# A third x buffer and a split LayerNorm in the output phase of a hybrid encoder layer

## The chip, the cores and the metric

The kernel runs on the 8 cores of one Trainium2 chip. Each core computes one of the 8 sequences of the batch (2048 tokens of 1024 features) by itself; nothing is exchanged between cores. The metric is the device time in microseconds of the slowest core.

## The reference, cut to what matters

```python
h = x @ w_in                                  # 1024 -> 4608 columns
qa, ka, va, za, qb, kb, vb, zb, ga, gb = split(h)
ya = windowed_sink_attention(qa, ka, va, sink) * silu(za) @ w_proj_a
yb = blockwise_global_attention(rope(rms(qb)), rope(rms(kb)), vb) * silu(zb) @ w_proj_b
y  = (sigmoid(ga + b0) * ya + sigmoid(gb + b1) * yb) @ w_out
r  = DN_ALPHA * x + y                         # from here on: the output phase
mu, var = mean(r), mean((r - mu)**2)          # over the 1024 features of a token
out = (r - mu) * rsqrt(var + LN_EPS) * g + b
```

## The kernel before, in words

The program is a list of operations, written down in one order by ordinary Python loops. Each operation names an engine, the keys that it reads and the keys that it writes (L51). An operation depends on the last writer of each key that it reads, and, for a key that it writes, on its last writer and on all its readers since; readers that are DMAs are kept in a list of their own (L62, L63), and whoever waits for one of them waits until that DMA has landed (L131). Each engine then runs its own operations strictly in the order in which they were written down, with semaphore waits where a dependency crosses engines. DMAs are issued by SP (the hardware queue) or by POOL; on SP too a DMA waits behind those written down before it.

The phases are the input projection, banded attention A, global attention B, the gated merge (`MT`), and the output phase. A phase change is a tiny DVE memset (`switch`, L267) on a region's key, which waits for all readers of that region.

The output phase has 16 tiles of 128 tokens. For tile t:

- PE: 16 matmuls of `MT` and `WO` into two of the eight PSUM banks (L618 to L621). Four tiles' results fit in PSUM at a time.
- DVE: residual add `r4 = DN_ALPHA * x4 + PSUM` (L626), two `bn_stats` (L632), `bn_aggr` (L634).
- SP: load of x for tile t+2 into the half of `X4` that the residual add has just read (L629, L609).
- ACT: Ln and Exp on one column, which make the inverse standard deviation (L636, L638).
- DVE: a one-column shift, minus mean times that (L639).
- ACT: normalise, an Identity with scale and bias over 1024 columns, in place in `r4` (L643).
- POOL: gain multiply, `o4 = r4 * LNG`, 1024 columns (L650).
- DVE: bias add of columns 0 to 639 back into `r4` (L651); POOL: bias add of columns 640 to 1023 (L652).
- SP: store of `r4` to the output (L654).

`R4` has three buffers (tile t uses number t mod 3), `X4` two, `O4` one. L608 to L644 are `p4_front(t)`, from the matmuls to normalise; L646 to L655 are `p4_back(t)`, from the gain multiply to the store. The order is front(0), then for each t front(t+1), back(t) (L657 to L661). The matmuls, activations and elementwise operations go through helpers, so that the profile shows them under L251 (matmul), L260 (activation) and L263 (elementwise).

Of the kernel before, what the change touches and what calls it, by code (L numbers as in the profile page):

```python
# [8 lines left out]
F32 = mybir.dt.float32  # L9
BF16 = mybir.dt.bfloat16  # L10
F32R = mybir.dt.float32r
AF = mybir.ActivationFunctionType
ALU = mybir.AluOpType
# [160 lines left out]
def build_program(dbg=None):  # L174
    nc = bass.Bass("TRN2", target_bir_lowering=False)
    d_xT = nc.dram_tensor("xT", [DM, SEQ], F32, kind="ExternalInput").ap()
    d_x = nc.dram_tensor("x", [SEQ, DM], F32, kind="ExternalInput").ap()
# [16 lines left out]
    with contextlib.ExitStack() as es:  # L194
        def sb(name, shape, dt):
            return es.enter_context(nc.sbuf_tensor(name, shape, dt))

        XT = sb("XT", [128, 8, SEQ], BF16)
        SZ = sb("SZ", [128, 8, SEQ], BF16)
        QR = sb("QR", [128, 24576], BF16)  # L200
        WROT = sb("WROT", [128, 2, 8, 512], BF16)
        CW = sb("CW", [128, 8192], F32)
        TT = sb("TT", [128, 6144], F32)
        LNG = sb("LNG", [128, DM], F32)
        LNB = sb("LNB", [128, DM], F32)
# [1 line left out]
        ESINK = sb("ESINK", [128, 4], F32)  # L207
        MATS = sb("MATS", [128, 256], F32)
        ONES = sb("ONES", [128, 64], BF16)
        STT = sb("STT", [128, 2, 12], F32)  # L210
        MV = sb("MV", [128, 2, 2], F32)
        SM = sb("SM", [128, 2, 2], F32)
        SCR = sb("SCR", [128, 8], F32)
        TUR = sb("TUR", [128, 2, 512], F32)
        TSQ = sb("TSQ", [128, 2, 512], F32)
# [17 lines left out]
        E2 = [TT[:, 4608 + 512 * i: 4608 + 512 * (i + 1)] for i in range(2)]  # L233
        PTA2 = TT[:, 3072:4608].bitcast(BF16).rearrange("p (s h q) -> p s h q", s=4, h=2)
        G3 = [TT[:, 512 * i: 512 * (i + 1)] for i in range(8)]
        X4 = [TT[:, 1024 * i: 1024 * (i + 1)] for i in range(2)]
        R4 = [TT[:, 2048 + 1024 * i: 2048 + 1024 * (i + 1)] for i in range(3)]
        O4 = [TT[:, 5120:6144]]
        MATSR = sb("MATSR", [128, 256], F32)
        BONES = MATSR[:, 0:128]  # L240
        PERM = MATSR[:, 128:256]
# [1 line left out]
        s = Sched(nc)  # L243
        RG_CW, RG_TT, RG_QR = ("RG", "CW"), ("RG", "TT"), ("RG", "QR")
        RG_PTB = ("RG", "PTB")

        def tsl(n, w=512):
            return slice(n * w, (n + 1) * w)
# [5 lines left out]
        def act(out, in_, func, reads, writes, bias=None, scale=None):  # L254
            kw = {}
            if bias is not None:
                kw["bias"] = bias
            if scale is not None:
                kw["scale"] = scale
            s.op("act", lambda e: e.activation(out=out, in_=in_, func=func, **kw), reads=reads, writes=writes)  # L260

        def tt(eng, out, in0, in1, op, reads, writes):
            s.op(eng, lambda e: e.tensor_tensor(out=out, in0=in0, in1=in1, op=op), reads=reads, writes=writes)  # L263
# [3 lines left out]
        def switch(rg):  # L267
            k = sw_n[0]
            sw_n[0] += 1
            s.op("dve", lambda e: e.memset(SCR[:, k:k + 1], 0.0), writes=[rg])  # L270
# [297 lines left out]
        for pos in range(5, 9):  # L568
            g = WSEQ[pos]
            slot = pos % 2  # L570
            if pos + 1 <= 8:
                load_w(WSEQ[pos + 1], (pos + 1) % 2)
            for oo in range(2):
                o = 2 * (g - 5) + oo
                for n in range(4):
                    inst = p3[0] % 2
                    p3[0] += 1
                    b0 = 4 * inst
                    for kc in range(8):
                        mm(PS[:, b0, :], WROT[:, slot, kc, oo * 128:(oo + 1) * 128], XT[:, kc, tsl(n)],  # L580
                           kc == 0, kc == 7, reads=[("W", slot, kc // 4), ("XT", n, kc // 4)], writes=[("PS", b0)])
                    for kc in range(8):
                        mm(PS[:, b0 + 1, :], WROT[:, slot, kc, 256 + oo * 128:256 + (oo + 1) * 128], XT[:, kc, tsl(n)],
                           kc == 0, kc == 7, reads=[("W", slot, kc // 4), ("XT", n, kc // 4)], writes=[("PS", b0 + 1)])
                    for kc in range(4):
                        mm(PS[:, b0 + 2, :], WPA[:, kc, tsl(o, 128)], SZ[:, kc, tsl(n)], kc == 0, kc == 3,
                           reads=[("WPA",), ("SZ", kc, n), RG_CW], writes=[("PS", b0 + 2)])
                    for kc in range(4):
                        mm(PS[:, b0 + 3, :], WPB[:, kc, tsl(o, 128)], SZ[:, 4 + kc, tsl(n)], kc == 0, kc == 3,
                           reads=[("WPB",), ("SZ", 4 + kc, n), RG_CW], writes=[("PS", b0 + 3)])  # L590
                    g0, g1, t2, t3 = (G3[4 * inst + i] for i in range(4))
                    kk = [("G3", 4 * inst + i) for i in range(4)]
                    act(g0, PS[:, b0, :], AF.Sigmoid, reads=[("PS", b0), ("CV",), RG_TT], writes=[kk[0]],
                        bias=CV[:, o:o + 1], scale=1.0)
                    act(g1, PS[:, b0 + 1, :], AF.Sigmoid, reads=[("PS", b0 + 1), ("CV",), RG_TT], writes=[kk[1]],
                        bias=CV[:, 8 + o:9 + o], scale=1.0)
                    tt("dve", t2, PS[:, b0 + 2, :], g0, ALU.mult, reads=[("PS", b0 + 2), kk[0], RG_TT], writes=[kk[2]])
                    tt("dve", t3, PS[:, b0 + 3, :], g1, ALU.mult, reads=[("PS", b0 + 3), kk[1], RG_TT], writes=[kk[3]])
                    tt("pool", MT[:, o, tsl(n)], t2, t3, ALU.add, reads=[kk[2], kk[3], RG_QR, RG_TT], writes=[("MT", o, n)])
# [4 lines left out]
            return nc  # L604
        switch(RG_TT)

        def load_x(t):
            inst = t % 2  # L608
            s.op("sp", lambda e: e.dma_start(out=X4[inst], in_=d_x[t * 128:(t + 1) * 128, :]),  # L609
                 reads=[RG_TT], writes=[("X4", inst)], dma=True)  # L610

        load_x(0)
        load_x(1)

        def p4_front(t):
            inst = t % 2
            yb0 = (t % 4) * 2
            for h in range(2):  # L618
                for kc in range(8):
                    mm(PS[:, yb0 + h, :], MT[:, kc, tsl(t, 128)], WO[:, kc, tsl(h)], kc == 0, kc == 7,  # L620
                       reads=[("MT", kc, t // 4), ("WO",), RG_CW, RG_QR], writes=[("PS", yb0 + h)])  # L621
            r4, x4 = R4[t % 3], X4[inst]
            kr, kx = ("R4", t % 3), ("X4", inst)
            r4v = r4.rearrange("p (h f) -> p h f", h=2)
            x4v = x4.rearrange("p (h f) -> p h f", h=2)
            s.op("dve", lambda e: e.scalar_tensor_tensor(  # L626
                out=r4v, in0=x4v, scalar=DN_ALPHA, in1=PS[:, yb0:yb0 + 2, :], op0=ALU.mult, op1=ALU.add),
                reads=[kx, ("PS", yb0), ("PS", yb0 + 1), RG_TT], writes=[kr])
            if t + 2 < 16:  # L629
                load_x(t + 2)  # L630
            for h in range(2):
                s.op("dve", (lambda h: lambda e: e.bn_stats(out=STT[:, inst, 6 * h:6 * h + 6], in_=r4[:, tsl(h)]))(h),  # L632
                     reads=[kr], writes=[("STT", inst, h)])
            s.op("dve", lambda e: e.bn_aggr(out=MV[:, inst, :], in_=STT[:, inst, :]),  # L634
                 reads=[("STT", inst, 0), ("STT", inst, 1)], writes=[("MV", inst)])
            act(SM[:, inst, 0:1], MV[:, inst, 1:2], AF.Ln, reads=[("MV", inst)], writes=[("SM0", inst)],  # L636
                bias=LN_EPS, scale=1.0)
            act(SM[:, inst, 0:1], SM[:, inst, 0:1], AF.Exp, reads=[("SM0", inst)], writes=[("SM0", inst)], scale=-0.5)  # L638
            s.op("dve", lambda e: e.scalar_tensor_tensor(  # L639
                out=SM[:, inst, 1:2], in0=MV[:, inst, 0:1], scalar=-1.0, in1=SM[:, inst, 0:1],  # L640
                op0=ALU.mult, op1=ALU.mult),
                reads=[("MV", inst), ("SM0", inst)], writes=[("SM1", inst)])
            act(r4, r4, AF.Identity, reads=[kr, ("SM0", inst), ("SM1", inst)], writes=[kr],  # L643
                bias=SM[:, inst, 1:2], scale=SM[:, inst, 0:1])  # L644

        def p4_back(t):  # L646
            inst = t % 2
            r4, o4 = R4[t % 3], O4[0]
            kr, ko = ("R4", t % 3), ("O4", 0)
            tt("pool", o4, r4, LNG[:], ALU.mult, reads=[kr, ("LNG",), RG_TT], writes=[ko])  # L650
            tt("dve", r4[:, 0:640], o4[:, 0:640], LNB[:, 0:640], ALU.add, reads=[ko, ("LNB",), RG_TT], writes=[kr])  # L651
            tt("pool", r4[:, 640:1024], o4[:, 640:1024], LNB[:, 640:1024], ALU.add, reads=[ko, ("LNB",), RG_TT],  # L652
               writes=[("R4b", t % 3)])
            s.op("sp", lambda e: e.dma_start(out=d_out[t * 128:(t + 1) * 128, :], in_=r4),  # L654
                 reads=[kr, ("R4b", t % 3), RG_TT], dma=True)  # L655

        p4_front(0)  # L657
        for t in range(16):
            if t + 1 < 16:
                p4_front(t + 1)  # L660
            p4_back(t)  # L661

        s.emit(es)
    return nc
# [92 lines left out]
```

How the kernel before makes its waits and increments, by code:

```python
        def run_stream(e, engobj):  # L118
            waited = {}
            def wait(semkey, sem, val):
                if waited.get(semkey, 0) >= val:
                    return
                waited[semkey] = val
                engobj.wait_ge(sem, val)
            for o in streams[e]:
                for d in o.deps:
                    p = ops[d]
                    if p.dma:
                        wait(("d",) + p.dsem, dsems[p.dsem[0]][p.dsem[1]], p.dval)
                    elif self._need_sync(p, o):
                        wait(("e", p.eng), esem[p.eng], p.cnt)
                if o.dma:
                    sem = dsems[o.dsem[0]][o.dsem[1]]
                    if o.dval > 16:
                        wait(("d",) + o.dsem, sem, o.dval - 16)
                    o.fn(engobj).then_inc(sem, 16)
                else:
                    ins = o.fn(engobj)
                    if o.signal:
                        ins.then_inc(esem[e], 1)
            if e in DMA_POOL:
                last = {}
                for o in streams[e]:
                    if o.dma:
                        last[o.dsem] = o.dval
                for k, v in last.items():
                    wait(("d",) + k, dsems[k[0]][k[1]], v)
```

## Time and profile before

| | us |
|---|---|
| median of 3 runs | 812.27 (812.2 to 812.96) |
| the profiled execution | 812.16 |
| its span, first to last instruction (core 7, the slowest) | 810.6 |
| spans of the 8 cores | 805.1 to 810.6 |
| busy PE / DVE / ACT / POOL | 699.7 / 317.9 / 436.7 / 172.5 |
| output phase, from the first x load to the end | 716.1 to 810.6 |

The profile is of one execution. Shares of busy time are means over phases with different limits: PE is busy for 86% of the whole span, but the last eighth of it, the output phase, has a balance of its own, and the change touches that phase. All positions below are microseconds from the start of the span.

### The profile page before, as it was taken

The page shows a single profiled execution, that of the slowest core. Times are in us where ns is not written, and L with a number is a line of the kernel's source. Part 1 is how long each engine was busy: PE and PEld are TensorE (multiplying, and loading weights), DVE is VectorE, ACT ScalarE, POOL GpSimd, SP SyncE. Part 2 cuts the span into 40 slices and gives each one's busy share as a digit, 9 for nine tenths or more (in the row PEclk, how much of TensorE's full clock was granted, in tenths as well). Part 3 has the DMA queues.
Part 4 walks back from the last instruction along what each step waited for, and adds up shares of the span by engine and source line. Part 5 has one row for each costly group of instructions (what it writes and reads, how often), then busy time and mean ns, then how long its engine had stood idle before and what let it go on. Part 6 is the DMA issues. An engine that isn't in the chain of part 4 may idle for free.

```text
span 810.6 us, 12752 instructions; the slowest of 8 cores (805.1 to 810.6 us)
## 1 busy us (share of the span) xinstructions
PE 699.7 (86%) x4208; PEld 286.2 (35%) x4208; DVE 317.9 (39%) x458; ACT 436.7 (54%) x594; POOL 172.5 (21%) x140
## 2 busy tenths in 40 slices
PE   0679999988877668999999999999999999998740
PEld 0234444633235442222222222224444444443210
DVE  0000135556567681332422423324222222238885
ACT  0223203134379798999999999993222222223332
POOL 4000004265630000000000000001232322227665
PEclk9999999999978888999999999999999999999985
DMA  9993303210049200000000000000030300025552
GB/s 207 162 144 52 53 1 53 32 20 2 0 60 166 38 2 1 1 2 2 1 1 1 1 1 1 2 0 2 1 53 1 53 0 1 1 99 206 205 206 115
DMA packets 21647, 39.49 MB, mean 49 GB/s; under 512 B 1232, under 2 KB 14672, under 8 KB 21328
## 3 DMA queue, kind: packets, MB, share of 16 engines
q0 software_dynamic: 16112, 18.61, 16.1%
q1 hardware_dynamic: 5472, 20.07, 7.2%
q8 instruction: 35, 0.57, 0.3%
q14 instruction: 28, 0.23, 0.1%
HBM read 48.91 MB, written 8.39 MB: 71 GB/s over the span
## 4 chain that ended last, share of the span: by engine, by line
PE 66%; DVE 10%; ACT 9%; DMA 6%; issue 5%; POOL 3%; DVEq 0%; ACTq 0%; POOLq 0%; SPq 0%
PE PS L251 66%; DMA XT<-xT 5%; ACT TT L260 4%; ACT CW L260 2%; DVE STT L632 2%; DVE TT L263 2%; DVE TT L626 2%; DVE CW L322 2%; ACT TSQ L260 1%; DVE TUR L326 1%; POOL TT L263 1%; ACT SM L260 1%; DMA TT<-x 1%; POOL XT L277 0%; POOL WROT L283 0%
## 5 line engine op out<-in xcount | busy, mean ns | idle before, releaser
L260 ACT ACTIVATE TT<-PS 128x1024 bf16<-128x1024 f32 (+2 forms) x320 | 281.9, 1057 | 8.8 <-PE PS L251 6.9
L251 PE MATMUL PS<-XT,WROT 128*128 128x512 bf16 x1088 | 247.4, 383 | 31.7 <-DMA XT<-xT 31.7
L251 PEld LDWEIGHTS PS<-XT,WROT 128*128 128x128 bf16 x1088 | 106.9, 99 | 169.1 <-issue 48.2
L251 PE MATMUL PS<-QR 64*128 64x512 bf16 (+2 forms) x640 | 124.1, 383 | 24.9 <-ACT TT L260 23.7
L251 PE MATMUL PS<-TT,QR 128*64 128x512 bf16 (+1 forms) x880 | 133.3, 343 | 2.7 <-DVE TT L263 2.4
L263 POOL TENSOR_TENSOR QR<-TT 128x512 bf16<-128x512 f32 x32 | 40.4, 1263 | 436.7 <-DVE TT L263 436.7
L251 PE MATMUL PS<-TT,ONES 128*64 128x512 bf16 (+1 forms) x880 | 126.2, 328 | 0.0
L432 DVE RECIPROCAL TT<-PS 128x512 f32<-128x512 f32 x16 | 53.7, 3358 | 164.2 <-PE PS L251 164.2
L263 DVE TENSOR_TENSOR TT<-PS,TT 128x512 f32<-128x512 f32 (+1 forms) x112 | 68.9, 616 | 124.6 <-PE PS L251 118.2
L260 ACT ACTIVATE TT<-PS,CV 128x512 f32<-128x512 f32 x64 | 43.9, 689 | 114.4 <-PE PS L251 114.4
L251 PEld LDWEIGHTS PS<-QR 64*128 64x128 bf16 x640 | 38.9, 93 | 146.1 <-issue 145.1
L251 PEld LDWEIGHTS PS<-TT,QR 128*64 128x64 bf16 x880 | 47.7, 116 | 70.0 <-issue 69.7
L251 PE MATMUL PS<-CW,QR 128*128 128x512 bf16 x256 | 56.7, 379 | 11.6 <-DVE TT L626 11.6
L251 PE MATMUL PS<-SZ,CW 128*128 128x512 bf16 x256 | 60.5, 379 | 0.0
L355 DVE CAST QR<-PS 128x512 bf16<-128x512 f32 x16 | 11.1, 692 | 103.1 <-PE PS L251 103.1
L251 PEld LDWEIGHTS PS<-TT,ONES 128*64 128x64 bf16 x880 | 49.8, 120 | 0.0
L263 POOL TENSOR_TENSOR TT<-TT,LNG 128x1024 f32<-128x1024 f32 x16 | 37.6, 2348 | 34.4 <-ACT TT L260 34.2
L260 ACT ACTIVATE SZ<-PS 128x512 bf16<-128x512 f32 x32 | 19.1, 598 | 40.7 <-PE PS L251 40.7
L251 PEld LDWEIGHTS PS<-CW,QR 128*128 128x128 bf16 x256 | 24.4, 97 | 43.6 <-issue 15.3
L260 ACT ACTIVATE CW<-PS 128x512 f32<-128x512 f32 x20 | 12.0, 598 | 51.7 <-PE PS L251 40.9
L263 DVE TENSOR_TENSOR TT<-TT 128x768 bf16<-128x768 bf16 (+1 forms) x64 | 33.6, 540 | 10.6 <-ACT TT L260 8.3
L283 POOL DMA_DIRECT2D WROT<-win x18 | 13.8, 773 | 103.9 <-PE PS L251 102.7
(43 smaller groups left out, 431.6 us busy)
## 6 DMA issues: line engine op xcount, KB each, us to landing
WROT<-win POOLq DMA_DIRECT2D x18, 512.0 KB, 9.8
TT<-x SPq DMA_DIRECT2D x16, 512.0 KB, 3.7
out<-TT SPq DMA_DIRECT2D x16, 512.0 KB, 2.8
XT<-xT POOLq DMA_DIRECT2D x8, 512.0 KB, 33.7
CW<-wo POOLq DMA_DIRECT2D x1, 2048.0 KB, 29.3
CW<-cos SPq DMA_DIRECT2D x1, 1024.0 KB, 8.6
CW<-sin SPq DMA_DIRECT2D x1, 1024.0 KB, 11.7
CW<-wpa POOLq DMA_DIRECT2D x1, 1024.0 KB, 11.4
```

The source lines that it names most:

```text
L251: s.op("pe", lambda e: e.matmul(out, lhsT=lhsT, rhs=rhs, start=start, stop=stop), reads=reads, writes=writes)
L260: s.op("act", lambda e: e.activation(out=out, in_=in_, func=func, **kw), reads=reads, writes=writes)
L263: s.op(eng, lambda e: e.tensor_tensor(out=out, in0=in0, in1=in1, op=op), reads=reads, writes=writes)
L283: s.op("pool", (lambda hf: lambda e: e.dma_start(out=WROT[:, slot, 4 * hf:4 * hf + 4, :], in_=d_win_v[:, 4 * hf:4 * hf + 4, g * 512:(g + 1 ...
L322: s.op("dve", lambda e: e.tensor_scalar_mul(out=tu, in0=pb, scalar1=CV[:, gcol:gcol + 1]), reads=[("PS", bank), ("CV",), RG_CW, ksq], writ ...
L326: s.op("dve", lambda e: e.tensor_copy(out=tur, in_=tu), reads=[ku], writes=[kur])
L355: s.op("dve", lambda e: e.tensor_copy(out=dst, in_=pb), reads=[("PS", bank), RG_QR], writes=[("QA", c, n)])
L432: s.op("dve", lambda e: e.reciprocal(out=e0, in_=PS[:, db, :]), reads=[("PS", db), RG_TT], writes=k0)
L626: s.op("dve", lambda e: e.scalar_tensor_tensor(out=r4v, in0=x4v, scalar=DN_ALPHA, in1=PS[:, yb0:yb0 + 2, :], op0=ALU.mult, op1=ALU.add), r ...
L632: s.op("dve", (lambda h: lambda e: e.bn_stats(out=STT[:, inst, 6 * h:6 * h + 6], in_=r4[:, tsl(h)]))(h), reads=[kr], writes=[("STT", inst, ...
```

## The change

The front and back of a tile become four pieces. A is the front up to Exp; B is the shift and normalise; C1 is the gain multiply; C2 is the two bias adds and the store. The loop issues, for each t, A(t+1), B(t), C1(t) and then C2 of the tile before, t-1. `X4` gets a third buffer, in the place that `O4` had, and x is loaded three tiles ahead; `O4` gets two buffers in the place of the projection weights `WPA`, which the merge phase has read by then, with one more `switch` to guard it. The small statistics tiles get a third buffer. `R4` keeps its three.

```diff
-        X4 = [TT[:, 1024 * i: 1024 * (i + 1)] for i in range(2)]
+        X4 = [TT[:, 0:1024], TT[:, 1024:2048], TT[:, 5120:6144]]
         R4 = [TT[:, 2048 + 1024 * i: 2048 + 1024 * (i + 1)] for i in range(3)]
-        O4 = [TT[:, 5120:6144]]
+        O4 = [CW[:, 0:1024], CW[:, 1024:2048]]
...
+        switch(RG_CWA)
+
         def load_x(t):
-            inst = t % 2
+            i3 = t % 3
...
         load_x(0)
         load_x(1)
+        load_x(2)
...
+        def p4_A(t):
...  (matmuls, residual add, load_x(t + 3), bn_stats, bn_aggr, Ln, Exp)
+        def p4_B(t):
+            i3 = t % 3
+            r4, kr = R4[i3], ("R4", i3)
             s.op("dve", lambda e: e.scalar_tensor_tensor(
-                out=SM[:, inst, 1:2], in0=MV[:, inst, 0:1], scalar=-1.0, in1=SM[:, inst, 0:1],
+                out=SM[:, i3, 1:2], in0=MV[:, i3, 0:1], scalar=-1.0, in1=SM[:, i3, 0:1],
                 op0=ALU.mult, op1=ALU.mult),
...
+            act(r4, r4, AF.Identity, reads=[kr, ("SM0", i3), ("SM1", i3)], writes=[kr],
+                bias=SM[:, i3, 1:2], scale=SM[:, i3, 0:1])
+
+        def p4_C1(t):
+            i3 = t % 3
+            o4, ko = O4[t % 2], ("O4", t % 2)
+            tt("pool", o4, R4[i3], LNG[:], ALU.mult, reads=[("R4", i3), ("LNG",), RG_TT, RG_CWA], writes=[ko])
+
+        def p4_C2(t):
+            i3 = t % 3
+            r4, kr = R4[i3], ("R4", i3)
+            o4, ko = O4[t % 2], ("O4", t % 2)
+            tt("dve", r4[:, 0:640], o4[:, 0:640], LNB[:, 0:640], ALU.add, reads=[ko, ("LNB",), RG_TT, RG_CWA], writes=[kr])
+            tt("pool", r4[:, 640:1024], o4[:, 640:1024], LNB[:, 640:1024], ALU.add,
+               reads=[ko, ("LNB",), RG_TT, RG_CWA], writes=[("R4b", i3)])
             s.op("sp", lambda e: e.dma_start(out=d_out[t * 128:(t + 1) * 128, :], in_=r4),
-                 reads=[kr, ("R4b", t % 3), RG_TT], dma=True)
-
-        p4_front(0)
+                 reads=[kr, ("R4b", i3), RG_TT], dma=True)
+
+        p4_A(0)
         for t in range(16):
             if t + 1 < 16:
-                p4_front(t + 1)
-            p4_back(t)
+                p4_A(t + 1)
+            p4_B(t)
+            p4_C1(t)
+            if t >= 1:
+                p4_C2(t - 1)
+        p4_C2(15)
```

## Rows read from the trace of the kernel before

**Rows 1.** Busy time by stretch, output phase: stretch, its length, then each engine.
```profile
735.82:791.90 56.08, 34.25 (x153) 14.19 (x151) 46.15 (x67) 18.11 (x34) 36.76 (x22) 0.95 0.59 207
```
**Rows 2.** Timeline, output phase: start, duration, engine, line, operation, [idle before <-releaser].
```profile
735.82 1.21 DVE L626 SCALAR_TENSOR_TENSOR TT<-TT,PS 128x1024 f32<-128x1024 f32 x1
...
778.02 3.61 PE L251 MATMUL PS<-CW,QR 128*128 128x512 bf16 x16 [1.49 <-DVE TT L626]
...
786.30 1.24 ACT L260 ACTIVATE TT<-TT,SM 128x1024 f32<-128x1024 f32 x1 [1.03 <-DVE SM L639]
786.86 1.21 DVE L626 SCALAR_TENSOR_TENSOR TT<-TT,PS 128x1024 f32<-128x1024 f32 x1
787.12 0.34 SPq L654 DMA_DIRECT2D out<-TT  x1
787.80 2.35 POOL L263 TENSOR_TENSOR TT<-TT,LNG 128x1024 f32<-128x1024 f32 x1 [1.62 <-ACT TT L260]
788.15 0.33 SPq L609 DMA_DIRECT2D TT<-x  x1
788.17 1.29 DVE L632 BATCH_NORM_STATS2 STT<-TT 128x6 f32<-128x512 f32 x2
789.56 0.21 DVE L634 BATCH_NORM_AGGREGATE MV<-STT 128x2 f32<-128x12 f32 x1
789.87 0.20 ACT L260 ACTIVATE SM<-MV 128x1 f32<-128x1 f32 x1 [2.32 <-DVE MV L634]
790.16 0.20 ACT L260 ACTIVATE SM<-SM 128x1 f32<-128x1 f32 x1
790.29 0.99 POOL L263 TENSOR_TENSOR TT<-TT,LNB 128x384 f32<-128x384 f32 x1
790.47 0.83 DVE L639 SCALAR_TENSOR_TENSOR SM<-MV,SM 128x1 f32<-128x1 f32 x1 [0.70 <-ACT SM L260]
791.22 0.81 DVE L263 TENSOR_TENSOR TT<-TT,LNB 128x640 f32<-128x640 f32 x1
791.39 1.24 ACT L260 ACTIVATE TT<-TT,SM 128x1024 f32<-128x1024 f32 x1 [1.03 <-DVE SM L639]
791.96 1.21 DVE L626 SCALAR_TENSOR_TENSOR TT<-TT,PS 128x1024 f32<-128x1024 f32 x1
```
**Rows 3.** Timeline, the first tiles of the output phase.
```profile
720.84 1.22 DVE L626 SCALAR_TENSOR_TENSOR TT<-TT,PS 128x1024 f32<-128x1024 f32 x1 [4.83 <-DMA TT<-x]
...
723.84 1.28 ACT L260 ACT_TABLE_LOAD   x1 [11.24 <-DVE MV L634]
...
725.43 0.20 ACT L260 ACTIVATE SM<-SM 128x1 f32<-128x1 f32 x1
...
725.98 1.22 DVE L626 SCALAR_TENSOR_TENSOR TT<-TT,PS 128x1024 f32<-128x1024 f32 x1
725.99 1.24 ACT L260 ACTIVATE TT<-TT,SM 128x1024 f32<-128x1024 f32 x1 [0.36 <-DVE SM L639]
...
729.60 0.16 DVE L639 SCALAR_TENSOR_TENSOR SM<-MV,SM 128x1 f32<-128x1 f32 x1 [0.70 <-ACT SM L260]
...
729.87 1.65 POOL L263 TENSOR_TENSOR TT<-TT,LNB 128x384 f32<-128x384 f32 x1
...
731.59 0.34 SPq L654 DMA_DIRECT2D out<-TT  x1
```
**Rows 4.** The chain that ended last: start, us, what; the first x load.
```profile
716.09 4.51 DMA TT<-x
```
**Rows 5.** DMA issues, stretch 735 to 792: KB each, median us to landing.
```profile
out<-TT SPq DMA_DIRECT2D x11, 512.0 KB, 2.8
```
**Rows 6.** The same from 790 to the end.
```profile
out<-TT SPq DMA_DIRECT2D x4, 512.0 KB, 2.6
```
**Rows 7.** All 16 stores by their tile: us from issue to landing.
```profile
DMA to landing us min/median/max: 2.6/2.8/3.4
```
**Rows 8.** Busy time by stretch, at the first x loads.
```profile
719.00:720.00 1.00, 1.00 (x6) 0.47 (x5) 0.00 (x0) 0.00 (x0) 0.00 (x0) 1.00 1.01 410
```
**Rows 9.** Timeline, the end of the output phase.
```profile
797.05 1.21 DVE L626 SCALAR_TENSOR_TENSOR TT<-TT,PS 128x1024 f32<-128x1024 f32 x1
...
805.57 1.63 POOL L263 TENSOR_TENSOR TT<-TT,LNB 128x384 f32<-128x384 f32 x1
```

More of the change, by code:

```diff
@@ L209, in build_program @@
         ONES = sb("ONES", [128, 64], BF16)
-        STT = sb("STT", [128, 2, 12], F32)
-        MV = sb("MV", [128, 2, 2], F32)
-        SM = sb("SM", [128, 2, 2], F32)
+        STT = sb("STT", [128, 3, 12], F32)
+        MV = sb("MV", [128, 3, 2], F32)
+        SM = sb("SM", [128, 3, 2], F32)
         SCR = sb("SCR", [128, 8], F32)
@@ L245, in build_program @@
         RG_PTB = ("RG", "PTB")
+        RG_CWA = ("RG", "CWA")
         def tsl(n, w=512):
@@ L586, in build_program @@
                         mm(PS[:, b0 + 2, :], WPA[:, kc, tsl(o, 128)], SZ[:, kc, tsl(n)], kc == 0, kc == 3,
-                           reads=[("WPA",), ("SZ", kc, n), RG_CW], writes=[("PS", b0 + 2)])
+                           reads=[("WPA",), ("SZ", kc, n), RG_CW, RG_CWA], writes=[("PS", b0 + 2)])
                     for kc in range(4):
                         mm(PS[:, b0 + 3, :], WPB[:, kc, tsl(o, 128)], SZ[:, 4 + kc, tsl(n)], kc == 0, kc == 3,
-                           reads=[("WPB",), ("SZ", 4 + kc, n), RG_CW], writes=[("PS", b0 + 3)])
+                           reads=[("WPB",), ("SZ", 4 + kc, n), RG_CW, RG_CWA], writes=[("PS", b0 + 3)])
                     g0, g1, t2, t3 = (G3[4 * inst + i] for i in range(4))
@@ L605, in build_program @@
         switch(RG_TT)
+        switch(RG_CWA)
         def load_x(t):
-            inst = t % 2
-            s.op("sp", lambda e: e.dma_start(out=X4[inst], in_=d_x[t * 128:(t + 1) * 128, :]),
-                 reads=[RG_TT], writes=[("X4", inst)], dma=True)
+            i3 = t % 3
+            s.op("sp", lambda e: e.dma_start(out=X4[i3], in_=d_x[t * 128:(t + 1) * 128, :]),
+                 reads=[RG_TT], writes=[("X4", i3)], dma=True)
         load_x(0)
         load_x(1)
-        def p4_front(t):
-            inst = t % 2
+        load_x(2)
+        def p4_A(t):
+            i3 = t % 3
             yb0 = (t % 4) * 2
@@ L621, in p4_front @@
                        reads=[("MT", kc, t // 4), ("WO",), RG_CW, RG_QR], writes=[("PS", yb0 + h)])
-            r4, x4 = R4[t % 3], X4[inst]
-            kr, kx = ("R4", t % 3), ("X4", inst)
+            r4, x4 = R4[i3], X4[i3]
+            kr, kx = ("R4", i3), ("X4", i3)
             r4v = r4.rearrange("p (h f) -> p h f", h=2)
@@ L628, in p4_front @@
                 reads=[kx, ("PS", yb0), ("PS", yb0 + 1), RG_TT], writes=[kr])
-            if t + 2 < 16:
-                load_x(t + 2)
+            if t + 3 < 16:
+                load_x(t + 3)
             for h in range(2):
[L632 to L635, printed above, removed]
@@ L636, in p4_front @@
-            act(SM[:, inst, 0:1], MV[:, inst, 1:2], AF.Ln, reads=[("MV", inst)], writes=[("SM0", inst)],
+                s.op("dve", (lambda h: lambda e: e.bn_stats(out=STT[:, i3, 6 * h:6 * h + 6], in_=r4[:, tsl(h)]))(h),
+                     reads=[kr], writes=[("STT", i3, h)])
+            s.op("dve", lambda e: e.bn_aggr(out=MV[:, i3, :], in_=STT[:, i3, :]),
+                 reads=[("STT", i3, 0), ("STT", i3, 1)], writes=[("MV", i3)])
+            act(SM[:, i3, 0:1], MV[:, i3, 1:2], AF.Ln, reads=[("MV", i3)], writes=[("SM0", i3)],
@@ L637, in p4_front @@
                 bias=LN_EPS, scale=1.0)
-            act(SM[:, inst, 0:1], SM[:, inst, 0:1], AF.Exp, reads=[("SM0", inst)], writes=[("SM0", inst)], scale=-0.5)
+            act(SM[:, i3, 0:1], SM[:, i3, 0:1], AF.Exp, reads=[("SM0", i3)], writes=[("SM0", i3)], scale=-0.5)
+        def p4_B(t):
+            i3 = t % 3
+            r4, kr = R4[i3], ("R4", i3)
             s.op("dve", lambda e: e.scalar_tensor_tensor(
-                out=SM[:, inst, 1:2], in0=MV[:, inst, 0:1], scalar=-1.0, in1=SM[:, inst, 0:1],
+                out=SM[:, i3, 1:2], in0=MV[:, i3, 0:1], scalar=-1.0, in1=SM[:, i3, 0:1],
@@ L641, in p4_front @@
                 op0=ALU.mult, op1=ALU.mult),
[L642 to L653, printed above, removed]
+                reads=[("MV", i3), ("SM0", i3)], writes=[("SM1", i3)])
@@ new lines, in p4_B @@
+            act(r4, r4, AF.Identity, reads=[kr, ("SM0", i3), ("SM1", i3)], writes=[kr],
[5 more added lines that the diff above has]
+        def p4_C2(t):
+            i3 = t % 3
+            r4, kr = R4[i3], ("R4", i3)
[3 more added lines that the diff above has]
+               reads=[ko, ("LNB",), RG_TT, RG_CWA], writes=[("R4b", i3)])
```

## The prediction

> **What bounds the kernel now.** I read the map of the span first. PE is full until about 740 us; then POOL, DVE and DMA rise and PE falls, and that stretch is the output phase, the one place where the change works. The chain that ended last goes through PE until 713.6 and from 716 on through DVE, ACT and POOL only, tile after tile, so a microsecond won or lost per tile there is a microsecond of the span.
>
> In the steady stretch [rows 1] DVE is busy 46.15 of 56.08 us, POOL 36.76, ACT 18.11, PE 34.25: no engine is full, so the period of a tile is a loop of waits. Its length comes from the residual adds (L626): the one at 735.82 and the one at 791.96 are 11 tiles apart, so 56.14 / 11 = 5.10 us a tile [rows 2]. The timeline shows the loop [rows 2]: normalise on ACT at 786.30, gain multiply on POOL at 787.80, POOL's bias add at 790.29, and then DVE's one-column shift (L639), which starts at 790.47 and ends as POOL's bias add ends; normalise of the next tile follows at 791.39. The shift alone takes 0.16 us [rows 3] but 0.83 here: it stands still while POOL adds. The loop is normalise, POOL, POOL, stalled shift, normalise: 791.39 - 786.30 = 5.09 us.
>
> That stall is a lock between the two engines: POOL's 384-column add is stretched from 0.99 to 1.65 us where it meets DVE's bias add [rows 2, 3].
>
> The store is not in this loop. It takes 2.6 to 3.4 us to land [rows 7], and the residual add that overwrites its `R4` buffer comes late: the store at 787.12 is of the buffer that the add after 791.96 takes, some 10 us later [rows 2].
>
> **What the change moves.** It takes the shift out of the loop above: B(t) runs one piece later than Exp(t), and POOL is idle then. It also moves the store. Before, the order was back(t-2), front(t), back(t-1), front(t+1). After, it is C2(t-2) and directly behind it A(t+1). Tiles t+1 and t-2 share an `R4` buffer, because `R4` has three and (t+1) - (t-2) = 3. The residual add of A(t+1) writes the key that the store of C2(t-2) reads, so DVE must wait until that store has landed, and the store was issued in the piece just before. Queued behind the waiting residual add on DVE are all statistics of tile t+1, the shift of tile t and the bias add of tile t-1; ACT's queue holds Ln and Exp of t+1 ahead of normalise of t; POOL's holds gain multiply of t ahead of bias add of t-1; and the next store waits for that bias add. Everything that could run early is behind the wait, so the whole way from one residual add to the next is in series.
>
> **The new period**, from the start of one residual add, each link start to start, all from [rows 2] unless said:
>
> - residual add to statistics: 788.17 - 786.86 = 1.31
> - statistics to aggregate: 789.56 - 788.17 = 1.39
> - aggregate to Ln: 0.31; Ln to Exp: 0.29; Exp itself: 0.20
> - Exp to normalise: not in the trace, since before there is a shift between them. The two ACT instructions Ln and Exp stand 0.10 apart (0.29 less 0.20, rounded); normalise after a shift has 0.36 of idle time [rows 3]. I take 0.10, the same engine being the nearer row, and keep 0 to 0.36. The shift is done by then: it follows the aggregate on DVE (0.28 after its start, 0.16 long), 0.4 us before Exp ends.
> - normalise to gain multiply: 787.80 - 786.30 = 1.50
> - gain multiply to POOL's bias add: 790.29 - 787.80 = 2.49, and that add: 0.99 (DVE's bias add is over by then, beside normalise)
> - to the issue of the store: 731.59 - (729.87 + 1.65) = 0.07 [rows 3]; I take 0.10
> - store to landing: 2.6, as in the stores that had no x load beside them [rows 6]. The x load of this period is issued 1.29 after the residual add began and has landed before the store begins. With loads beside them it is 2.8 [rows 5], at most 3.4 [rows 7].
> - landing to residual add: the first x load landed at 716.09 + 4.51 = 720.60 [rows 4], and the add began at 720.84 [rows 3]: 0.24.
>
> Sum: 1.31 + 1.39 + 0.31 + 0.29 + 0.20 + 0.10 + 1.50 + 2.49 + 0.99 + 0.10 + 2.60 + 0.24 = 11.52 us, against 5.10.
>
> By the Trainium skill (DMA: Bandwidth & Descriptors, the cost per DMA) a transfer takes about 2.0 us plus its bytes at 436 GB/s, an estimate of 3.2 us for 512 KB where the trace has 2.6 to 2.8; by that figure the sum would be 12.1 us a tile, and the time some 8 us above my forecast. Its rule in the same page's summary, to issue a DMA early and wait on it late, speaks against this change, which brings issue and wait next to each other.
>
> **Start.** Tiles 0 to 2 have free buffers. The residual add of tile 0 stays at 720.84 [rows 3]. The third x load is issued behind the other two; if it shared their bandwidth, 0.5 MB at 410 GB/s [rows 8] would delay the first by up to 1.3 us, if served in order by 0. I take 0. The added memset is one like those that exist, under 0.1, beside the x load. Without a shift in between, add 1 begins after the aggregate, at 720.84 + 1.31 + 1.39 + 0.28 = 723.8, where before it was 725.98; ACT's table load (723.84 to 725.12) lies beside it. Its Exp ends at 727.35, normalise(0) is at 727.45, gain multiply(0) at 728.95. Add 2 begins at 727.1; its Exp ends at 730.6, normalise(1) is at 730.7, gain multiply(1) at 732.2, bias add(0) on POOL at 734.7 to 735.7. The store goes at 735.8 and lands at 738.4, and residual add 3, the first that waits, begins at 738.6. Twelve periods on, add 15 begins at 738.6 + 12 x 11.52 = 876.9, against 797.05 [rows 9].
>
> **End.** Counted from add 15: gain multiply(14) at 5.1 to 7.45; then both engines add bias at once, 1.65 on POOL [rows 3], to 9.25; gain multiply(15) to 11.7; POOL's bias add(14) meets DVE's bias add(15), 1.65 again, to 13.45; bias add(15) to 14.55; store at 14.65, landed at 17.25; 0.7 to the end of the span (before: add over at 805.57 + 1.63, store 0.1 later, 2.6 to land, end at 810.6) [rows 6, 9]. That is 17.95, against 810.6 - 797.05 = 13.55. The span becomes 876.9 + 17.95 = 894.8, and with the 1.56 us between span (810.6) and time (812.16) of the profiled execution 896.4 us. That execution lies 0.1 us from the median.
>
> **PE** stays off the path. It may run four tiles ahead and needs 3.61 us a tile [rows 2]; at half its clock 7.2, still under 11.52.
>
> **The rivals.**
>
> 1. The store is out of the way and the change does what its words say: a deeper pipeline. It would then be bound by the lock: POOL 2.49 + 0.99 and DVE's two instructions that meet it, 0.16 + 0.81, one after the other, 4.45 us. From add 2 (727.1), 13 x 4.45 + 17.95 gives a span of 802.9, a time of 804.5, faster. It decides if the period comes out below (810.6 - 17.95 - 727.1) / 13 = 5.04. For it: the stall of the shift is real and goes. Against it: the three `R4` buffers, and the list of DMA readers in the scheduler. For a period of 5.04 the store would have to be issued and landed within what is now the wait, which the 6 us of POOL and ACT work ahead of it exclude. The Trainium skill (SBUF — State Buffer, on the shared port pair) says that the lock is exclusive and held for a whole instruction; the trace agrees (0.83 for 0.16).
> 2. The residual add is released when the bias adds are done, not when the store has landed. The period loses 0.10 + 2.60: 8.82; add 3 at 735.9; the span is 735.9 + 105.8 + 17.95 = 859.7, the time 861.2. Against it: L131 waits for the DMA's own semaphore.
> 3. The wait is as I say, but the stores of eight cores disturb each other's loads, and each takes the 3.4 us of the slowest one [rows 7]: 0.8 x 14 = 11 us more, 907.6. For it: one store in the trace was that slow; against it: these phases move less data per microsecond than now.
>
> **How the numbers follow.** Forecast 0.81 (888 to 905), rival 3 0.09, rival 2 or some other shortening of the chain 0.05, rival 1 0.05. The price of the unknown links: Exp to normalise 0 to 0.36 is -1.3 to +3.4 us over 13 periods, the first x load 0 to +1.3, the landings 0 to +11; a wrong link of half a microsecond that I don't see would be 6.5 either way. So 886 to 908. A measurement of this kernel tells a change from none at about 0.2%: faster 0.04, within it 0.01, slower 0.95.
>
> **What would show it.** Right: residual adds 11 to 12 us apart from tile 3 on, each with about 7 us of idle time before it, ended by the store; the shift back at 0.16 us; the first two residual adds 3.0 us apart. Wrong: residual adds 4.5 us apart (rival 1), or DVE's idle time ended by POOL and a period near 8.8 (rival 2). A period right in its kind but off by more than 0.8 us would mean a link that I mis-sized.

## The result: slower by a tenth, one wait for each tile

| | us |
|---|---|
| before, median of 8 runs | 812.46 |
| changed, median of 8 runs (890.21 to 892.03) | 891.34 |
| ratio, 95% interval | 1.0971 (1.0959 to 1.0983) |
| changed: the profiled execution, its span (core 0) | 891.63, 890.1 |

The forecast was 896.4 us with a range of 886 to 908. Some runs here and below fell into the chip's disturbed state, in which one die is slower; ratios are taken without them, and where a median holds them the ratio is the number to read.

In the changed kernel a helper's line is one higher (L252, L261, L264); residual add is L630, statistics L636, aggregate L638, shift L647, x load L612, store L666. In the kernels with four and five buffers they are one to five lines higher again (residual add L632, helpers L253, L262 and L265, store L671).

The waits of the changed kernel from 740 to 860 us (engine, what waited, what it waited for: us in total, times, longest us):

```profile
ACT SM L261 <- DVE SM L647: 103.7, 11, 9.5
POOL CW L264 <- ACT TT L261: 85.4, 11, 7.8
DVE TT L630 <- DMA out<-TT: 78.9, 11, 7.3
```

Each residual add stands still for some 7 us until a store has landed; the ACT and POOL waits are the same hole seen further down the chain. The stretch of ten tiles by engine, as in [rows 1] (stretch, length, busy PE, PEld, DVE, ACT, POOL, granted clock, DMA share, GB/s):

```profile
740.43:851.01 110.58, 49.12 (x144) 17.29 (x144) 35.94 (x61) 15.38 (x30) 32.93 (x20) 0.73 0.26 95
```

110.58 us for ten tiles is 11.06 a tile, where [rows 2] gave 5.10; DVE is busy for a third of it. One period in the timeline of the changed kernel, to hold against [rows 2]:

```profile
839.95 1.22 DVE L630 SCALAR_TENSOR_TENSOR TT<-TT,PS 128x1024 f32<-128x1024 f32 x1 [7.24 <-DMA out<-TT]
841.25 0.33 SPq L612 DMA_DIRECT2D TT<-x  x1
841.27 1.28 DVE L636 BATCH_NORM_STATS2 STT<-TT 128x6 f32<-128x512 f32 x2
842.66 0.21 DVE L638 BATCH_NORM_AGGREGATE MV<-STT 128x2 f32<-128x12 f32 x1
842.79 0.14 DVE L647 SCALAR_TENSOR_TENSOR SM<-MV,SM 128x1 f32<-128x1 f32 x1
842.94 0.83 DVE L264 TENSOR_TENSOR TT<-CW,LNB 128x640 f32<-128x640 f32 x1
842.97 0.20 ACT L261 ACTIVATE SM<-MV 128x1 f32<-128x1 f32 x1 [9.43 <-DVE SM L647]
843.26 0.20 ACT L261 ACTIVATE SM<-SM 128x1 f32<-128x1 f32 x1
843.37 1.22 ACT L261 ACTIVATE TT<-TT,SM 128x1024 f32<-128x1024 f32 x1
844.74 2.34 POOL L264 TENSOR_TENSOR CW<-TT,LNG 128x1024 f32<-128x1024 f32 x1 [7.76 <-ACT TT L261]
847.03 0.99 POOL L264 TENSOR_TENSOR TT<-CW,LNB 128x384 f32<-128x384 f32 x1
848.15 38.83 SPq L666 DMA_DIRECT2D out<-TT  x6
851.01 1.22 DVE L630 SCALAR_TENSOR_TENSOR TT<-TT,PS 128x1024 f32<-128x1024 f32 x1 [7.25 <-DMA out<-TT]
```

The reader is to see a staircase: with few exceptions each row starts about when the one above it ends (the x load and DVE's bias add run beside it). (The row at 848.15 holds the last six stores merged; its start is the store that the add at 851.01 waits for.) The chain that ended last says the same in two rows (start, us, what):

```profile
759.73 2.62 DMA out<-TT
...
762.58 1.23 DVE TT L630
```

The shift, which stood for 0.83 us before, takes 0.14. What the change set out to remove is gone, 0.7 us, and yet the period is 6 us longer. No residual add of these ten tiles waits for an x load; what the deeper x loads are worth alone is tested below.

Where the phase begins and ends, from the same timeline:

```profile
722.56 1.22 DVE L630 SCALAR_TENSOR_TENSOR TT<-TT,PS 128x1024 f32<-128x1024 f32 x1 [5.04 <-DMA TT<-x]
...
725.51 1.22 DVE L630 SCALAR_TENSOR_TENSOR TT<-TT,PS 128x1024 f32<-128x1024 f32 x1
...
731.41 1.25 DVE L647 SCALAR_TENSOR_TENSOR SM<-MV,SM 128x1 f32<-128x1 f32 x1
...
740.43 1.22 DVE L630 SCALAR_TENSOR_TENSOR TT<-TT,PS 128x1024 f32<-128x1024 f32 x1 [6.85 <-DMA out<-TT]
...
873.13 1.22 DVE L630 SCALAR_TENSOR_TENSOR TT<-TT,PS 128x1024 f32<-128x1024 f32 x1 [7.26 <-DMA out<-TT]
```

Adds 0 and 1 are 2.95 us apart, add 3 is the first that waits, and add 15 follows twelve periods later.

### The profile page after: what moved, and what is told of

Same layout as the page of the kernel before. It is cut to its first block, busy times and chain, and to the rows that moved or that the text cites. A ratio compares the mean times of both kernels' runs of the same rounds, so it can differ in the third digit from the quotient of the medians.

```text
span 890.1 us, 12734 instructions; the slowest of 8 cores (884.7 to 890.1 us)
## 1 busy us (share of the span) xinstructions
PE 716.5 (80%) x4208; PEld 289.5 (33%) x4208; DVE 311.5 (35%) x459; ACT 434.4 (49%) x594; POOL 171.4 (19%) x140
## 4 chain that ended last, share of the span: by engine, by line
PE 61%; ACT 10%; issue 9%; DMA 8%; DVE 7%; POOL 3%; ACTq 0%; POOLq 0%; DVEq 0%; SPq 0%
PE PS L252 61%; ACT TT L261 6%; DMA XT<-xT 5%; DMA out<-TT 4%; DVE STT L636 2%; ACT CW L261 2%; DVE TT L630 2%; POOL TT L264 2%; DVE CW L323 1%; ACT TSQ L261 1%; DVE TUR L327 1%; POOL CW L264 1%; POOL XT L278 0%; ACT SM L261 0%; DVE SM L647 0%
## 5 line engine op out<-in xcount | busy, mean ns | idle before, releaser
L261 ACT ACTIVATE TT<-PS 128x1024 bf16<-128x1024 f32 (+2 forms) x320 | 281.7, 1053 | 10.6 <-PE PS L252 8.6
L252 PE MATMUL PS<-XT,WROT 128*128 128x512 bf16 x1088 | 249.9, 386 | 29.9 <-DMA XT<-xT 29.9
L252 PEld LDWEIGHTS PS<-XT,WROT 128*128 128x128 bf16 x1088 | 107.4, 99 | 169.3 <-issue 49.6
L252 PE MATMUL PS<-QR 64*128 64x512 bf16 (+2 forms) x640 | 123.2, 379 | 27.3 <-ACT TT L261 26.2
L252 PE MATMUL PS<-TT,QR 128*64 128x512 bf16 (+1 forms) x880 | 132.4, 339 | 3.8 <-DVE TT L264 3.5
L252 PE MATMUL PS<-TT,ONES 128*64 128x512 bf16 (+1 forms) x880 | 124.8, 323 | 0.0
L264 POOL TENSOR_TENSOR QR<-TT 128x512 bf16<-128x512 f32 x32 | 40.5, 1265 | 437.3 <-DVE TT L264 437.3
L252 PE MATMUL PS<-CW,QR 128*128 128x512 bf16 x256 | 73.5, 456 | 48.3 <-DVE TT L630 48.3
L264 DVE TENSOR_TENSOR TT<-PS,TT 128x512 f32<-128x512 f32 (+1 forms) x112 | 68.8, 615 | 123.8 <-PE PS L252 118.5
L261 ACT ACTIVATE TT<-PS,CV 128x512 f32<-128x512 f32 x64 | 43.8, 687 | 114.5 <-PE PS L252 114.5
L252 PEld LDWEIGHTS PS<-QR 64*128 64x128 bf16 x640 | 39.0, 93 | 147.6 <-issue 146.2
L252 PEld LDWEIGHTS PS<-TT,QR 128*64 128x64 bf16 x880 | 47.1, 113 | 70.4 <-issue 70.0
L261 ACT ACTIVATE SM<-MV 128x1 f32<-128x1 f32 x16 | 3.2, 203 | 125.2 <-DVE SM L647 123.8
L252 PE MATMUL PS<-SZ,CW 128*128 128x512 bf16 x256 | 60.5, 379 | 0.0
L264 POOL TENSOR_TENSOR CW<-TT,LNG 128x1024 f32<-128x1024 f32 x16 | 37.8, 2364 | 115.7 <-ACT TT L261 115.5
L252 PEld LDWEIGHTS PS<-CW,QR 128*128 128x128 bf16 x256 | 28.2, 113 | 93.4 <-issue 74.7
L630 DVE SCALAR_TENSOR_TENSOR TT<-TT,PS 128x1024 f32<-128x1024 f32 x16 | 19.5, 1222 | 98.6 <-DMA out<-TT 93.4
L252 PEld LDWEIGHTS PS<-TT,ONES 128*64 128x64 bf16 x880 | 48.8, 117 | 0.0
L261 ACT ACTIVATE SZ<-PS 128x512 bf16<-128x512 f32 x32 | 19.1, 597 | 42.1 <-PE PS L252 42.1
L264 DVE TENSOR_TENSOR TT<-TT 128x768 bf16<-128x768 bf16 (+1 forms) x64 | 33.7, 540 | 11.7 <-ACT TT L261 9.4
```

What stands on the lines that cost most here:

```text
L252: s.op("pe", lambda e: e.matmul(out, lhsT=lhsT, rhs=rhs, start=start, stop=stop), reads=reads, writes=writes)
L630: s.op("dve", lambda e: e.scalar_tensor_tensor(out=r4v, in0=x4v, scalar=DN_ALPHA, in1=PS[:, yb0:yb0 + 2, :], op0=ALU.mult, op1=ALU.add), r ...
```

## The experiments

The theory: the residual add of tile t+1 overwrites the buffer of tile t-2, whose store is issued in the piece just before it, so one tile's whole way is in series. Its rival: the split order itself is slow, and the store only collects waiting that would fall elsewhere.

**Four buffers.** The key and index of `R4` become t mod 4.

```diff
+        R4 = R4 + [CW[:, 2048:3072]]
-            r4, x4 = R4[i3], X4[i3]
+            ir = t % 4
+            r4, x4 = R4[ir], X4[i3]
...
```

> The changed kernel with four R4 buffers (the fourth lies in the place of WPB). Theory: the loss is the residual add's wait for a store that was issued just before it. With four buffers it waits for the store of one piece earlier, the serial way of 11.06 us then spans two tiles, so 5.53 us a tile; the first tile that waits is 4. Adds 14 and 15 then begin near 796 and 799, and the time is about 817 us (814 to 826), still over the kernel before. Rival, that the split order itself is slow (normalise behind the next tile's Ln and Exp, bias add behind the next gain multiply) and the store only takes over waiting that would fall elsewhere: the period stays at 8.4 us or more, 855 us or more.

Measured: 821.53 us (818.97 to 824.81), ratio 1.0108 (1.0081 to 1.0136). Seventy of the 79 us are gone with one more buffer, and the rival with them. It is still slower than the kernel before. Adds in the timeline of this kernel:

```profile
775.83 1.22 DVE L632 SCALAR_TENSOR_TENSOR TT<-TT,PS 128x1024 f32<-128x1024 f32 x1 [3.32 <-DMA out<-TT]
...
779.56 1.21 DVE L632 SCALAR_TENSOR_TENSOR CW<-TT,PS 128x1024 f32<-128x1024 f32 x1
...
788.18 1.22 DVE L632 SCALAR_TENSOR_TENSOR TT<-TT,PS 128x1024 f32<-128x1024 f32 x1 [3.58 <-DMA out<-TT]
...
799.33 1.22 DVE L632 SCALAR_TENSOR_TENSOR TT<-TT,PS 128x1024 f32<-128x1024 f32 x1 [2.38 <-DMA out<-TT]
```

One add in each pair waits, as the theory has it. The expected pair was 11.06 us; the first here takes 12.35, the second 11.15, and the three pairs before them 11.9 to 12.1. The excess is the landing of the store that was waited for. The one for the add at 788.18 was issued at 784.05, with an x load issued 0.5 us behind it, and landed 3.9 us later, where 2.6 had been reckoned. The one for the add at 799.33 had no x load left beside it and took 2.7.

**Five buffers.** As above, with t mod 5 and `CW[:, 3072:4096]` as the fifth.

> The changed kernel with five R4 buffers (the fourth and fifth lie in the place of WPB). Theory: the serial way spans three tiles, 3.7 us each, so the store is off the path and the next limit shows: the lock between DVE and POOL, 4.3 to 5.0 us a tile. Time 802 to 812 us. The rival that the split order itself is slow: 855 us or more.

Measured: 803.83 us, ratio 0.9884 (0.9868 to 0.9901); on another chip 805.38, 0.9896 (0.9880 to 0.9913). (The repeat had been expected at 803 to 804 us; on that chip the kernel before took 813.92.) It beats both kernels, by a little over 1% against the kernel before. No add waits for a store in the first trace, and one, for 0.24 us, in the trace of the repeat. The order of the change is sound; it lacked two buffers. The timeline of this kernel:

```profile
775.41 1.21 DVE L632 SCALAR_TENSOR_TENSOR CW<-TT,PS 128x1024 f32<-128x1024 f32 x1
...
778.54 1.00 POOL L265 TENSOR_TENSOR TT<-CW,LNB 128x384 f32<-128x384 f32 x1
778.69 1.53 DVE L265 TENSOR_TENSOR TT<-CW,LNB 128x640 f32<-128x640 f32 x1
...
780.14 1.21 DVE L632 SCALAR_TENSOR_TENSOR CW<-TT,PS 128x1024 f32<-128x1024 f32 x1
...
783.43 0.81 DVE L265 TENSOR_TENSOR TT<-CW,LNB 128x640 f32<-128x640 f32 x1
...
784.17 1.21 DVE L632 SCALAR_TENSOR_TENSOR TT<-TT,PS 128x1024 f32<-128x1024 f32 x1
```

4.73 and 4.03 us in turn, 4.38 on average. DVE is now the engine that is nearly full (busy for 32.64 of the 35.01 us from 745.13 to 780.14), and that time holds its stalls on the lock: in every second tile its bias add stands for 0.7 us (1.53 for 0.83) behind POOL's. That the lock is the next limit is read from this trace; no run with five buffers takes all the stalls away.

**A small store.**

```diff
-            s.op("sp", lambda e: e.dma_start(out=d_out[t * 128:(t + 1) * 128, :], in_=r4),
+            s.op("sp", lambda e: e.dma_start(out=d_out[t * 128:(t + 1) * 128, 0:128], in_=r4[:, 0:128]),
```

> The changed kernel, but each store writes only columns 0 to 127 of its tile (64 KB of 512; the rest of the output is left out). Theory: the landing is a link of the period. The smallest load in the trace of before, 16 KB, landed in 1.8 us, so a 64 KB store should land in 1.8 to 2.0, and each of 13 waits shrinks by 0.6 to 0.8: 881 to 884 us. Rival, that the add is released by the bias adds and not by the landing: no change, 891 us.

Measured: 877.91 us, ratio 1.0796 (1.0778 to 1.0814). Lower than expected, because the 64 KB landed sooner than I had put it (DMA issues of this kernel from 745 to 790: KB each, median us to landing):

```profile
out<-TT SPq DMA_DIRECT2D x5, 64.0 KB, 1.6
```

The landing lost 2.62 - 1.6 = 1.0 us and the period 11.06 - 10.04 = 1.02 (adds at 739.65 and 860.14, twelve periods). So the landing is a link of the chain at its full price, and the release by the bias adds alone is out. The Trainium skill (DMA: Bandwidth & Descriptors, Anatomy of one DMA — SWDGE (gpsimd) path) gives a transfer a fixed part of about 2.0 us plus its bytes at 436 GB/s, fitted on transfers issued from GpSimd. Here 64 KB take 1.6 and 512 KB 2.6 from SP: the measurement decides, both lie 0.5 to 0.6 us under it.

**The x loads alone**, on the kernel before.

```diff
-        X4 = [TT[:, 1024 * i: 1024 * (i + 1)] for i in range(2)]
+        X4 = [TT[:, 0:1024], TT[:, 1024:2048], TT[:, 5120:6144]]
-        O4 = [TT[:, 5120:6144]]
+        O4 = [CW[:, 0:1024]]
...
-            if t + 2 < 16:
-                load_x(t + 2)
+            if t + 3 < 16:
+                load_x(t + 3)
```

> The kernel before with only the third x buffer and x loaded three tiles ahead (its one O4 buffer lies in the place of WPA). Theory: x landed in 3.7 us and had some 9 us, so nothing waits for it after the first: 812 us, within 0.2%; the third load at the start could delay the first by up to 1.3 us. Rival, that the deeper x loads are worth something by themselves: 810 us or less.

Measured: 813.81 against 813.13 us, ratio 1.0004 (0.9994 to 1.0015): no difference. The half of the change that its name gives first is worth nothing here either way.

**The shift without a second tensor**, on the kernel before.

```diff
-            s.op("dve", lambda e: e.scalar_tensor_tensor(
-                out=SM[:, inst, 1:2], in0=MV[:, inst, 0:1], scalar=-1.0, in1=SM[:, inst, 0:1],
+            s.op("dve", lambda e: e.tensor_scalar(
+                out=SM[:, inst, 1:2], in0=MV[:, inst, 0:1], scalar1=SM[:, inst, 0:1], scalar2=-1.0,
```

> The kernel before with only the one-column shift written as tensor_scalar (the inverse deviation comes in as a scalar per partition, so that one SBUF tensor is read, not two). Theory of the stall: the shift stands still because it and POOL's bias add both want the shared lock, which a DVE instruction with one SBUF tensor does not need. It then takes about 0.16 us, the loop is DVE's own chain of 4.5 us a tile, and the time falls by 13 x 0.6, to about 804 us. Rival, that DVE is stopped by something else while POOL adds (or that any DVE instruction of this kind needs the lock): 812 us.

Measured: 808.68 us, ratio 0.9937 (0.9921 to 0.9954): faster by 0.6%, half of what I expected. The timeline of this kernel:

```profile
779.01 1.00 POOL L263 TENSOR_TENSOR TT<-TT,LNB 128x384 f32<-128x384 f32 x1
...
779.74 0.21 DVE L639 TENSOR_SCALAR SM<-MV,SM 128x1 f32<-128x1 f32 x1 [0.70 <-ACT SM L260]
...
780.61 1.21 DVE L626 SCALAR_TENSOR_TENSOR TT<-TT,PS 128x1024 f32<-128x1024 f32 x1
...
784.35 1.36 DVE L263 TENSOR_TENSOR TT<-TT,LNB 128x640 f32<-128x640 f32 x1
...
785.63 1.21 DVE L626 SCALAR_TENSOR_TENSOR TT<-TT,PS 128x1024 f32<-128x1024 f32 x1
```

The shift at 779.74 runs in 0.21 us beside POOL's bias add, where [rows 2] have 0.83. So the lock theory of the old stall holds. But DVE's own bias add comes next and still reads two tensors: in every second tile it is the one to stand (1.36 for 0.81), and periods of 4.48 (776.13 to 780.61) and 5.02 alternate. The Trainium skill (SBUF — State Buffer, SBUF: two separate sides) says that a DVE instruction wants the shared pair when it has two SBUF inputs or runs in a 2-port mode. On the two inputs this run agrees (0.83 with two, 0.21 with one); the 2-port mode no run here shows.

**Both together**, five buffers and this shift.

> Five R4 buffers and the shift as tensor_scalar, both on the changed kernel. With five buffers alone the period alternated between 4.03 and 4.73 us, and the shift stood still for 0.2 to 0.4 us behind POOL's gain multiply or bias add. Theory: without the shift's stall the period is that of DVE's own instructions and of what DVE's bias add still waits for the lock, 4.0 to 4.2 us: 13 x 0.2 to 0.4 less than five buffers alone, 798 to 801 us. Rival: the stall only moves on to the bias add behind it, as in the kernel before with this edit: no change against five buffers, 803 to 804 us.

Measured: 805.27 us, ratio 0.9898 (0.9883 to 0.9913), against 805.38 of five buffers alone on the same chip: the rival. The timeline of this kernel shows the stall one instruction on:

```profile
775.73 0.19 DVE L650 TENSOR_SCALAR SM<-MV,SM 128x1 f32<-128x1 f32 x1
...
776.03 1.53 DVE L265 TENSOR_TENSOR TT<-CW,LNB 128x640 f32<-128x640 f32 x1
...
780.46 1.20 DVE L265 TENSOR_TENSOR TT<-CW,LNB 128x640 f32<-128x640 f32 x1
```

The bias add that took 1.53 us in every second tile still does, and most of those between now take 1.2, where with five buffers alone they took 0.81 (783.43 above). So the 0.3 us that the shift of those tiles gave up is taken again one instruction later.

**Bias adds ahead of the gain multiply**, three buffers.

```diff
             p4_B(t)
-            p4_C1(t)
             if t >= 1:
                 p4_C2(t - 1)
+            p4_C1(t)
```

> The changed kernel, three R4 buffers, with one pair of pieces exchanged: the bias adds and store of tile t-1 are issued ahead of the gain multiply of tile t. Theory: POOL's bias add no longer stands behind a gain multiply that waits for the same tile's residual add; the loop then goes through the gain multiply of the tile's own store and spans two tiles, about 11.2 us, 5.6 a tile; where bias adds of the two engines meet, some tenths more. Time 820 to 832 us. Rival, that three buffers and the store's landing set the time wherever the pieces stand: only the gain multiply of 2.3 us leaves the loop, 8.7 us a tile, about 862 us.

Measured: 838.63 and 839.86 us, ratio 1.0324 (1.0303 to 1.0344), between what the theory and the rival gave. The period is 7.10 us (adds at 736.55 and 821.71, twelve periods). The chain of this kernel tells why (start, us, what):

```profile
782.79 0.84 DVE TT L264
...
784.21 2.73 DMA out<-TT
...
787.18 1.23 DVE TT L630
```

The store waits for two bias adds, and I had followed only POOL's. DVE's stands behind the waiting residual add and the statistics: 2.98 us to it, 0.84, 0.1 to 0.6 to the store, 2.6 to 3.7 to land, 0.23. That is a second loop, of one tile, beside the one through POOL.

**The same with no bias add on DVE.**

```diff
-            tt("dve", r4[:, 0:640], ...)
-            tt("pool", r4[:, 640:1024], ...)
+            tt("pool", r4, o4, LNB[:], ALU.add, reads=[ko, ("LNB",), RG_TT, RG_CWA], writes=[kr, ("R4b", i3)])
```

> The kernel with the pieces exchanged (bias adds and store of tile t-1 ahead of the gain multiply of tile t), and besides POOL does the whole bias add, 1024 columns, DVE none. Theory, from the chain of the exchanged kernel, whose period was 7.1 us where 5.6 had been expected: its loop went through DVE's bias add, which stands behind the waiting residual add and the statistics (2.98 + 0.83 + 0.2 to the store, 2.7 to land, 0.23). With no bias add on DVE the loop is the one over two tiles through POOL: 3.4 to normalise, 1.4, 2.35, 0.1, 2.35, 0.1, 2.65, 0.23 = 12.6, so 6.3 us a tile, 10 us less than the exchanged kernel: 826 to 832 us. Rival, that the 7.1 us come from something else (the store's landing, POOL): as before or, POOL having 1.4 us more to do for each tile, slower: 838 us or more.

Measured: 838.91 to 841.37 us, ratio 1.0319 (1.0299 to 1.0340): by its time the rival, no better than with DVE's share. By its trace the loop did move to POOL. Adds 12 to 15 came 6.3 us apart as worked out (802.91, 809.19, 815.54, 821.91), but from 740.09 to 802.91, while x was still being loaded, the mean was 62.82 / 9 = 7.0. In the chain of this kernel:

```profile
763.96 5.00 DMA out<-TT
...
769.19 1.23 DVE TT L630
...
778.96 3.02 DMA out<-TT
...
782.21 1.23 DVE TT L630
```

and in its issues on SP:

```profile
770.49 0.33 SPq L612 DMA_DIRECT2D TT<-x  x1
770.91 0.38 SPq L664 DMA_DIRECT2D out<-TT  x1
```

Landings of 2.8 to 5.1 us in that stretch go with the longer periods: the store at 770.91, issued 0.42 us behind an x load, took 4.8. That they ate what the shorter loop gave is an argument from these rows. That DVE's bias add made the 7.1 us of the kernel ahead of it is read from that kernel's chain; this run, in which POOL also has more to do and the landings are longer, does not prove it.

## Why the prediction was right, step by step

- **The new wait** was the step that decided, and the trace names it as predicted: from tile 3 on every residual add is ended by the landing of the store of the tile three before. Four and five buffers take it away in the two steps that were worked out for them.
- **The period** was forecast at 11.52 and came out at 11.06. From residual add to Exp the links held to 0.01 us, the landing to 0.02. Three were too long: Exp to normalise, put at 0.30 from the start of Exp, was 0.11; normalise to gain multiply 1.37 and not 1.50; gain multiply to POOL's bias add 2.29 and not 2.49. For the first and the third the rows of before had the second instruction waiting for the one ahead of it on the same engine. In the changed order it does not depend on that one (normalise belongs to tile t, Exp to t+1; the bias add to t-1, the gain multiply to t) and follows without a gap: normalise starts 0.09 us before Exp is over, which lies outside the 0 to 0.36 that the prediction kept open. Together the three are 0.52 a tile; small links the other way leave 0.46, and 12 x 0.46 = 5.5 us.
- **That the gap hangs on the dependence** shows again in the kernel with the bias adds ahead of the gain multiply, where the pair on POOL depends once more: the gap is back (780.14 less 777.65 + 2.35 is 0.14).
- **The second link** goes with the order of the semaphore waits. Before, POOL's sequencer still has two more waits to take, 0.06 us each, after the one that ACT's normalise ends; in the changed order they have passed by then. Tile 0 of before, which has neither, has the short gap too: its normalise begins at 725.99 and takes 1.24 [rows 3], and its gain multiply follows 0.15 later, as in the changed kernel. No run changes this order alone.

The two places, in the timeline of the kernel with the bias adds first and in that of before:

```profile
777.65 2.35 POOL L264 TENSOR_TENSOR CW<-TT,LNG 128x1024 f32<-128x1024 f32 x1 [3.45 <-ACT TT L261]
...
780.14 0.99 POOL L264 TENSOR_TENSOR TT<-CW,LNB 128x384 f32<-128x384 f32 x1
```

```profile
727.38 2.35 POOL L263 TENSOR_TENSOR TT<-TT,LNG 128x1024 f32<-128x1024 f32 x1 [11.57 <-ACT TT L260]
```

- **Start.** From add 0 to add 3 it took 17.87 us, forecast 17.8. Two errors cancel in this: the shift of tile 1 met POOL's gain multiply and stood for 1.25 us, which I had not seen coming, and the shorter links gave it back. Add 0 itself came 1.7 us later than in the profile of before. Of this 1.5 us is where the first x load was issued (717.57 for 716.09): the profiled core is another one, and over the eight cores of the two profiles add 0 lies anywhere from 715.3 to 722.6. The first x load took 4.75 us for 4.51 on these two cores, and 3.9 for 3.8 as a mean of eight, so the third load behind it cost about nothing, as assumed. That this late start hid a part of the error in the periods is luck.
- **End.** 890.1 - 873.13 = 16.97, forecast 17.95. The links shortened above give 0.3 of it; and of the two engines that meet at the lock it was DVE that stood (1.53 for 0.83), not POOL, whose bias add took 0.99 where 1.65 had been put.
- **Sum.** On the span +1.8 at the start, -5.5 in the periods, -1.0 at the end: -4.7, from 894.8 to 890.1. The term that was mis-sized most is the gap between neighbours on one engine, 0.39 of the 0.52.
- **Two readings of before** were wrong, without harm to the forecast. The store at 787.12 is that of tile 11, and the add that overwrites its buffer is tile 14's, at 791.96 itself [rows 2]: 4.8 us after the issue and not some 10. The store landed 2.7 us after its issue, so the kernel before had some 2 us to spare and not 7. And the chain that ended last does hold one landing of a store behind the first x load (731.59, 2.90 us), ahead of the steady stretch.
- **PE** ran with a granted clock of 0.73 over the ten tiles and was in nobody's way: DVE's only waits of weight there are for the store.
- **The rivals.** No part of the time went the way of rival 1, though a bound like it appears once the store is out of the way: five buffers took 803.83 us against the 804.5 worked out for it, with a period of 4.38 against 4.45. That the numbers come so near is partly luck. The rival's sum has POOL and DVE's two instructions one after the other without a gap, but in the trace of five buffers POOL waits for normalise 0.7 and 1.5 us in turn, and it is DVE that hardly waits. Rival 2 is excluded by the small store. Rival 3 did not occur in the changed kernel, whose x load is over some 3 us before its store begins. Landings that long did occur where an order brought load and store together, as in the last experiment; whether loads of the same core or of others stretch them, no run separates.

## What to carry to other kernels

Before a stage is split for a deeper pipeline, count for each buffer how many pieces lie between the issue of the last transfer that reads it and the next instruction that writes it: where that count falls to none, the transfer's landing and everything queued in front of its issue become serial. A buffer helps where its count is short (`R4` here), not where the data already come early (x here). In estimating a chain, take a gap between neighbours on one engine from a pair that depends on each other only if the new pair does too.

## What the runs showed of the hardware

- A 512 KB store on SP's queue landed in 2.6 us in the changed kernel, where no load was near it. With a load of the same size issued 0.5 to 0.8 us behind it, it took 2.9 to 3.9 (four and five buffers; up to 4.6 in the repeat), and issued 0.4 to 0.8 us behind such a load 4.2 to 5.1 (the last experiment). Distance alone does not tell: of two stores issued 1.8 us behind a load one took 3.2 and one 5.0 there. In a loop through a landing the loads near the store are part of the price.
- A stall on the lock between DVE and POOL did not go when the instruction that met it was changed: it passed to the next DVE instruction with two SBUF tensors. On the kernel before the shift's 0.83 us became 0.21, and the bias add in every second tile 1.36 for 0.81; with five buffers the bias adds between went from 0.81 to 1.20.
